# Two output linears in turn, and another order and another engine inside the first later attention

### What is the reference?

```python
def hybrid_layer(x, ...):
    h = rmsnorm(x, norm_mix)
    q_a, k_a, v_a, f_a, q_b, kv_b, g_b, gate_a, gate_b = split(h @ w_in)
    o_a = fox_attention(q_a, k_a, v_a, cumsum(log_sigmoid(f_a + b)))   # "fox": 8 heads, causal, with forget gates
    y_a = from_heads(o_a) @ w_o_fox
    kc, vc = compress_blocks(...)                                       # 31 compressed keys and values
    o_c, o_s, o_w = nsa_attention(q_n, kc, vc, ks, vs, kw, vw)          # compressed, "sel", "win"
    o_n = g[0] * o_c + g[1] * o_s + g[2] * o_w
    y_b = from_heads(o_n) @ w_o_nsa
    mixed = sigmoid(gate_a) * y_a + sigmoid(gate_b) * y_b
    x = x + mixed @ w_out
    h = rmsnorm(x, norm_mlp)
    return x + square(relu(h @ w_up)) @ w_down
```

### Which lines change?

It does five things in each of the two later layers.

- The first two output linears (`ph["out"][0]`, `[1]`) are computed in turn, chunk by chunk, each chunk waiting for `mix_split`; before, the first was done whole and then the second.
- At the start of the fox attention, VectorE scales the first two rows ahead of `attend` (right after their minima), TensorE transposes them before the scores of units 2 and 3, and the scores of units 4 to 7 come ahead of the transposition of units 2 and 3.
- At the end of it, TensorE computes the values of the last but one group before the scores of the next attention, and the last compressed transposition before the transposition of the last two units.
- ScalarE copies the last transposed compressed softmax (`compressed_keep(u0, 3)`) before the exponentials of the next attention instead of after two of them.
- The rounding of the fox output from bank 6 (`hi`) goes from ScalarE to VectorE, ahead of VectorE's own subtraction (`lo`).

```diff
@@ -554,11 +554,11 @@
                                           ident, start=True, stop=True)
                 mm.then_inc(norm_row, 1)
 
-            def linear_pair(ta, tb, ready, n=None):
+            def linear_pair(ta, tb, hi, lo, ready, n=None):
 
                 for c in range(DC):
-                    linear(ta, hn_hi, hn_lo, S, DC, ready, part=(c, c + 1))
-                    linear(tb, hn_hi, hn_lo, S, DC, part=(c, c + 1))
+                    linear(ta, hi, lo, S, DC, ready, part=(c, c + 1))
+                    linear(tb, hi, lo, S, DC, part=(c, c + 1))
                     if n is not None and c == 3:
                         norm_rows(n)
 
@@ -680,12 +680,17 @@
 
                 for g in range(8):
                     j = u0 + 4 * g
-                    if g:
+                    if g == 0:
+                        turn(j, u0)
+                        scores(j + 2, u0, freed)
+                    elif g == 1:
+                        scores(j, u0, freed)
+                        scores(j + 2, u0, freed)
+                        turn(j - 2, u0)
+                    else:
                         turn(j - 4, u0)
                         scores(j, u0, freed, 4)
                         turn(j - 2, u0)
-                    else:
-                        scores(j + 2, u0, freed)
                     if g % 2 == 0 and g:
                         compressed_turn(u0, g // 2 - 1)
                     if g >= 2:
@@ -693,10 +698,10 @@
                     if g % 2 == 0:
                         compressed_scores(u0, g // 2)
                 turn(un - 4, u0)
+                group_values(un - 8)
                 scores(un, u0, freed, 4)
+                compressed_turn(u0, 3)
                 turn(un - 2, u0)
-                compressed_turn(u0, 3)
-                group_values(un - 8)
                 pe.wait_ge(c_kept, TT * (LIN_OF[u0] + 1))
                 linear(gate_tiles[0], hn_hi, hn_lo, S, DC)
                 group_values(un - 4)
@@ -836,7 +841,7 @@
                 linear(t, mix_hi, mix_lo, S, DC, part=(4, DC))
             for t in OUT1[2:]:
                 linear(t, mix_hi, mix_lo, S, DC)
-            linear_pair(UP1[0], UP1[1], (norm_lo, 2 * DC), 2)
+            linear_pair(UP1[0], UP1[1], hn_hi, hn_lo, (norm_lo, 2 * DC), 2)
             for t in UP1[2:]:
                 linear(t, hn_hi, hn_lo, S, DC)
             for n, t in enumerate(DN1):
@@ -858,7 +863,7 @@
                             pe.wait_ge(cmp_full, 2 * l + tiles[jobs[i]][1] // 2 + 1)
                         linear_w1(jobs[i], 0)
                     elif i == 0:
-                        linear_pair(jobs[0], jobs[1], (norm_lo, DC * (3 + 2 * l)), 3 + 2 * l)
+                        linear_pair(jobs[0], jobs[1], hn_hi, hn_lo, (norm_lo, DC * (3 + 2 * l)), 3 + 2 * l)
                     elif i == len(jobs) - 1:
                         linear(jobs[i], hn_hi, hn_lo, S, DC, part=(0, 4))
                         pe.wait_ge(*took(ph["in"][1]))
@@ -923,12 +928,13 @@
                     if m == 0:
                         pe.wait_ge(o_lo, outputs_before(u1))
                     linear(nsa_, yn_hi, yn_lo, S, 4, base=4)
-                for n, t in enumerate(ph["out"]):
-                    linear(t, mx_hi, mx_lo, S, DC, (mix_split, DC * l) if n == 0 else None)
+                linear_pair(ph["out"][0], ph["out"][1], mx_hi, mx_lo, (mix_split, DC * l))
+                for t in ph["out"][2:]:
+                    linear(t, mx_hi, mx_lo, S, DC)
                 for half in range(2):
                     up = ph[f"up{half}"]
                     if half == 0:
-                        linear_pair(up[0], up[1], (norm_lo, DC * (4 + 2 * l)), 4 + 2 * l)
+                        linear_pair(up[0], up[1], hn_hi, hn_lo, (norm_lo, DC * (4 + 2 * l)), 4 + 2 * l)
                     for t in up[2 * (1 - half):]:
                         linear(t, hn_hi, hn_lo, S, DC)
                     for n, t in enumerate(ph[f"down{half}"]):
@@ -1037,21 +1043,19 @@
                         keep_turned(j - 3)
                     if g % 2:
                         compressed_exp(u0, g // 2)
+                    if g == 8:
+                        compressed_keep(u0, 3)
                     exp_row(j)
                     exp_row(j + 1)
                     if g:
                         keep_turned(j - 2)
                         keep_turned(j - 1)
-                    if g % 2 == 0 and g:
+                    if g in (2, 4, 6):
                         compressed_keep(u0, g // 2 - 1)
                     exp_row(j + 2)
-                    if g >= 2:
-                        round_output(j - 8)
                     exp_row(j + 3)
                 for g in range(1, 17):
                     j = un + 4 * (g - 1)
-                    if g == 1:
-                        round_output(un - 4)
                     keep_turned(j)
                     keep_turned(j + 1)
                     act.wait_ge(*took(gate_tiles[g - 1]))
@@ -1063,11 +1067,6 @@
                     if g < 16:
                         for u in range(j + 5, j + 8):
                             exp_row(u)
-
-            def round_output(j):
-                act.wait_ge(pv_done, outputs_before(j) + 1)
-                hi, _ = group_output(j)
-                A(hi, ps[6][:, 0:2 * P].rearrange("p (h n) -> p h n", n=P), ACT.Copy).then_inc(o_hi, 1)
 
             def compressed_exp(u0, t):
                 done = TT * LIN_OF[u0] + t
@@ -1407,12 +1406,11 @@
                                     ALU.mult).then_inc(p_scaled, 1)
 
             def write_output(j, hi, lo, n):
+                dve.wait_ge(pv_done, outputs_before(j) + 1)
                 src = ps[6][:, 0:n]
                 if len(hi.shape) == 3:
                     src = src.rearrange("p (h n) -> p h n", n=P)
-                if units[j][0] != "fox":
-                    dve.wait_ge(pv_done, outputs_before(j) + 1)
-                    V.tensor_copy(hi, src).then_inc(o_hi, 1)
+                V.tensor_copy(hi, src).then_inc(o_hi, 1)
                 dve.wait_ge(o_hi, outputs_before(j) + 1)
                 V.tensor_tensor(lo, src, hi.bitcast(f32), ALU.subtract).then_inc(o_lo, 1)
 
@@ -1433,7 +1431,8 @@
                     if g:
                         minima(j)
                     minima(j + 2)
-                    scale_rows(j)
+                    if g:
+                        scale_rows(j)
                     if g >= 2:
                         write_output(j - 8, *group_output(j - 8), 2 * P)
                     if g % 2 == 0 and g < 8:
@@ -1673,6 +1672,7 @@
                                                   par[0:NCMP, a_:a_ + P].rearrange("p (g d) -> p g d", g=2), ALU.add)
                         ins.then_inc(cmp_kept, 1)
                         minima(FIRST["fox", l])
+                        scale_rows(FIRST["fox", l])
                     if i < len(jobs) and tiles[jobs[i]][0] == "cp":
                         dve.wait_ge(blocks_done, filled(jobs[i]))
                         V.scalar_tensor_tensor(out=qa[:, tiles[jobs[i]][1], :], in0=ps[tiles[jobs[i]][4]][:, :], scalar=-0.125,
```

### What did one profiled run look like?

The page is one execution under the profiler, slowest core; times in us unless marked ns, Lnnn a source line. Parts: engine busy times, 40 slices in busy tenths (PEclk is TensorE's granted clock), DMA queues, the critical chain, the costliest instruction groups (busy, mean ns, idle before and its releaser), DMA issues.

```text
span 2234.1 us, 29900 instructions
## 1 busy us (share of the span) xinstructions
PE 2197.9 (98%) x11019; PEld 1749.9 (78%) x11019; DVE 1154.6 (52%) x1918; ACT 612.5 (27%) x1451; POOL 1496.3 (67%) x679
## 2 busy tenths in 40 slices
PE   8999999999999989999999999999999999999998
PEld 6876788888887857778888888878667788888886
DVE  8769667773353175557640243542655567411422
ACT  5247222221021165531220121111555512200210
POOL 7650687778875614449887788756334487887884
PEclk9999999999999999999999999999999999999999
DMA  5320233333333301113333333233111122333332
GB/s 192 111 76 1 76 94 95 101 98 102 105 94 113 113 29 53 52 57 97 92 104 94 94 100 98 85 113 113 58 39 58 58 85 88 101 103 95 95 97 73
DMA packets 54921, 195.79 MB, mean 88 GB/s; under 512 B 7312, under 2 KB 7312, under 8 KB 54544
## 3 DMA queue, kind: packets, MB, share of 16 engines
q1 hardware_dynamic: 52496, 187.85, 27.2%
q10 hardware_dynamic: 2304, 6.22, 0.8%
HBM read 191.82 MB, written 2.10 MB: 87 GB/s over the span
## 4 chain that ended last, share of the span: by engine, by line
PE 87%; DVE 7%; ACT 3%; issue 2%; DMA 0%; POOL 0%; SPq 0%; DVEq 0%
PE bank L491 25%; PE bank L493 25%; PE bank L492 25%; PE bank L616 3%; PE bank L606 3%; PE bank L653 1%; PE bank L507 1%; DVE t L1293 1%; ACT prow L1010 1%; PE bank L577 1%; PE bank L635 1%; DVE tmp L1757 1%; DVE prow L1406 1%; PE bank L656 1%; ACT pT L1022 1%
## 5 line engine op out<-in xcount | busy, mean ns | idle before, releaser
L436 POOL TENSOR_TENSOR w_hi<-w_raw,zero 128x1024 fp32r<-128x1024 f32 x336 | 651.9, 1940 | 685.8 <-PE bank L493 672.2
L439 POOL TENSOR_TENSOR w_lo<-w_raw,w_hi 128x1024 fp32r<-128x1024 f32 x336 | 845.5, 2516 | 26.3
L491 PE MATMUL bank<-hn_hi,w_hi 128*128 128x512 f32 x1632 | 648.6, 397 | 6.3 <-POOL w_lo L439 2.8
L493 PE MATMUL bank<-hn_hi,w_lo 128*128 128x512 f32 x1632 | 635.9, 390 | 0.0
L492 PE MATMUL bank<-hn_lo,w_hi 128*128 128x512 f32 x1632 | 635.6, 389 | 0.0
L491 PEld LDWEIGHTS bank<-hn_hi,w_hi 128*128 128x128 f32 x1632 | 306.5, 188 | 76.0 <-issue 4.8
L492 PEld LDWEIGHTS bank<-hn_lo,w_hi 128*128 128x128 f32 x1632 | 306.6, 188 | 64.6 <-issue 3.4
L493 PEld LDWEIGHTS bank<-hn_hi,w_lo 128*128 128x128 f32 x1632 | 306.3, 188 | 64.8
L491 PE MATMUL bank<-hid_hi,w_hi 128*128 128x512 f32 x688 | 267.7, 389 | 0.0
L493 PE MATMUL bank<-hid_hi,w_lo 128*128 128x512 f32 x688 | 267.6, 389 | 0.0
L492 PE MATMUL bank<-hid_lo,w_hi 128*128 128x512 f32 x688 | 267.6, 389 | 0.0
(11 more groups left out here) (294 smaller groups left out, 2664.2 us busy)
## 6 DMA issues: line engine op xcount, KB each, us to landing
w_raw<-wstream SPq DMA_DIRECT2D x352, 512.0 KB, 3.6
x<-xT SPq DMA_DIRECT2D x4, 512.0 KB, 7.8
out<-yout ACTq DMA_DIRECT2D x8, 256.0 KB, 2.2
mem_x<-memT SPq DMA_DIRECT2D x1, 1024.0 KB, 12.4
lnc<-lncount ACTq DMA_DIRECT2D x1, 1024.0 KB, 5.9
cs<-trig ACTq DMA_DIRECT2D x2, 512.0 KB, 4.3
par<-params ACTq DMA_DIRECT2D x1, 696.0 KB, 5.8
bc<-bconst ACTq DMA_DIRECT2D x1, 664.0 KB, 7.1
```

Of the source, the lines that this page charges most:

```text
L436: nc.gpsimd.tensor_tensor(w_hi[:, slot, :], w_raw[:, slot, :], zeros, ALU.add).then_inc(w_rounded, 1)
L439: nc.gpsimd.tensor_tensor(w_lo[:, slot, :], w_raw[:, slot, :], w_hi[:, slot, :].bitcast(f32), ALU.subtract).then_inc(w_split, 1)
L491: nc.tensor.matmul(ps[bank][:, 0:cols_], wh, a_h, start=c == 0, stop=False)
L493: mm = nc.tensor.matmul(ps[bank][:, 0:cols_], wl, a_h, start=False, stop=c == chunks - 1)
```

### What were the times without the change?

| | before |
|---|---|
| median of three runs | 2236.04 us |
| the profiled execution: its own time | 2235.87 us |
| its span in the trace | 2234.1 us |
| TensorE matmul busy | 2197.9 us (98%) |
| VectorE busy | 1154.6 us (52%) |
| ScalarE busy | 612.5 us (27%) |
| GpSimd busy | 1496.3 us (67%) |
| fox attention of the first such layer, 785.40 to 833.40 us: TensorE / VectorE / ScalarE busy | 42.04 / 39.53 / 33.03 us |
| the stretch of 150.60 us behind it: TensorE busy | 150.60 us |
| granted TensorE clock, whole run | 0.999 |

### What did the forecast say?

TensorE was taken to bound the kernel nearly everywhere. Terms of 1.0 + 0.4 + 1.3 + 1.3 = 4.0 us per layer, 8.0 us in two, gave 2228.0 us, taken as 2228.2, range 2225.6 to 2232.0.

### Did it help?

Run time stayed within half a per cent, down by 0.21%.

The changed kernel took 2231.63 us (median of 15 runs, 2231.12 to 2234.57), the kernel before 2236.93 us (15 runs, 2235.5 to 2237.3): ratio 0.9979, 95% interval 0.9972 to 0.9985. It is faster by about 5 us; 8 had been forecast. Its profiled execution took 2231.35 us with a span of 2229.6 us, 4.5 us less than the span before. The medians are further apart than the profiled executions because the runs of the kernel before fall into two groups, five from 2235.5 to 2236.04 us, the profiled one among them, and ten from 2236.78 to 2237.3 us.

The account below looks back on a forecast made before the run.

Parts of the forecast that it names:

- Moving the scaling of the first two rows forward: Start of the fox attention: scaling holds VectorE 0.55 us in the chain; moved into VectorE's idle time it gives about 0.4 us.
- The rounding on VectorE: Fox attention groups: a copy of about 0.4 us fits VectorE's idle 0.81 and 0.77 us; about 1.3 us over seven groups.
- The new order at the end: End of the fox attention: values ahead of the scores and an earlier cprobT copy start the gate linear about 1.3 us sooner.
- With the first two output linears taken chunk by chunk in turn: Output linears: fourteen chunks come before TensorE's wait for the last chunk of mx, which goes: 1.0 us per layer.
- What the stretches lose the kernel loses: Later layers' fox attention and before the output linears: all pieces lie on the path, with gapless TensorE work behind them.

### Why was the prediction right in the attention and wrong behind the output linears?

Forecast was a saving of 8 us, to 2228.2 us. Measured were 2231.63 us against 2236.93 us, a saving of 5.3 us by the medians and of 4.5 us between the two profiled executions. **The main cause of the faster time is the fox attention, which gives 3.18 and 3.40 us in the two layers; the main cause of the missing part is that taking two output linears in turn costs 1.97 us behind them in each layer.** With that part undone alone the kernel took 2229.63 us, 2.0 us less than with it; put alone into the kernel before, it took 2239.27 us against 2236.84 us.

- *Moving the scaling of the first two rows forward gives about 0.4 us.* The size is near, the cause is not shown: from the first scores to the first product with values took 15.61 and 15.40 us instead of 16.12 and 16.11, so 0.51 and 0.71 us, but TensorE's new order at the start lies in this stretch too, and no run undid one of them alone. The scaling was not the fixed 0.55 us that the forecast read: in the second layer of the kernel before it took 1.56 us, and at its new place it takes 1.45 us.
- *The rounding on VectorE fills idle time before the subtraction and gives about 1.3 us per layer.* Right in mechanism and size. Of the spacings between products with values the first stayed; then they shrank by 0.32 to 0.35 us in one kind of group and by 0.13 us in the other, where 0.3 and 0.1 had been forecast. With the rounding alone back on ScalarE, the five spacings in the middle took 27.52 us instead of 26.61 and the end 6.23 instead of 5.81: 1.33 us per layer.
- *The new order at the end gives about 1.3 us.* Right: with the old order alone (TensorE's and ScalarE's together) the end took 7.14 us instead of 5.81, 1.33 us.
- *With the first two output linears taken chunk by chunk in turn, TensorE has work in place of the wait for the last chunk of their input `mx`: 1.0 us per layer.* The wait went. The term was 0.42 us in the first layer, where the second linear now waits 0.6 us for its PSUM bank, and 1.31 us in the second layer, where no wait is left (64 chunks of 0.68 us are 43.52 us, the time of that stretch).
- *What the stretches lose the kernel loses, since the stretch behind each is TensorE work without gaps.* This is the step that failed. It holds behind the attention. Behind the output linears there is the next normalisation, whose sum TensorE needs after four chunks of two up linears. Before the change TensorE waited 0.21 us there: VectorE's chain was already what ended last. The prediction had counted no price for what the new order does to the engines that feed that point. Taking the output linears in turn was to give 1.0 us per layer; with the price it cost 1.55 us in the first layer and 0.65 us in the second.

TensorE's row at that point, of the kernel before:

```profile
1081.75 0.70 PE L519 MATMUL bank<-t,fc 128*128 128x512 f32 x1 [0.21 <-DVE t L1293]
```

What the new order does is this. Taken in turn, the two linears free their weight blocks together, at the end, in a ring of three. GpSimd stands idle for 6.00 us and then splits without pause, at 5.11 us a block (1043.88 to 1048.99 us, start to start), while TensorE uses one in 5.44 us; it does not catch up before the up linears. Before the change it paused 0.74 us in each block. The changed kernel's GpSimd rows:

```profile
1043.88 2.34 POOL L436 TENSOR_TENSOR w_hi<-w_raw,zero 128x1024 fp32r<-128x1024 f32 x1
1046.29 2.73 POOL L439 TENSOR_TENSOR w_lo<-w_raw,w_hi 128x1024 fp32r<-128x1024 f32 x1
1048.99 2.34 POOL L436 TENSOR_TENSOR w_hi<-w_raw,zero 128x1024 fp32r<-128x1024 f32 x1
```

VectorE's addition of two SBUF operands for the normalisation had begun in the pause and taken 0.68 us; now it lasts until just behind the end of the GpSimd operation, 2.84 us. Residual, rounding and last addition follow it, so the sum is ready 7.74 us after the start of the first up matmul (1072.28 to 1080.02 us) instead of 5.76 us (1075.94 to 1081.70 us). The 1.4 us in which TensorE waits for GpSimd's block lie within that time: without them it would have waited for VectorE. They are a second sign of the same late release, and were not an additional price.

Two runs bind this to GpSimd's pauses. With only two chunks of the second linear drawn forward, which fills the wait for `mx` and frees the first block well before the second, the kernel took 2226.69 us, 4.9 us less than the changed one. With the linears wholly in turn but half of GpSimd's `w_lo` work left out for ten blocks of each layer, it took 2227.36 us, and the loss was gone: 6.10 us from the first up matmul to the one behind the norm product, where the changed kernel had 8.34 and the kernel before 6.37. So it was not VectorE's own work on two outputs that come at once: they come at once in that run too. No run separates the two places where the lateness shows (VectorE's addition and TensorE's wait for the block); that VectorE's is the later one is read from the order of ends in the trace.

The rule is in the Trainium skill, "SBUF — State Buffer", section "Who interferes with whom": a VectorE instruction with two SBUF inputs contends with a GpSimd instruction that reads SBUF, and the one that comes second waits for the other to finish. The trace agrees: 0.68 us when begun in a pause, 2.84 us here when not, and 0.68 to 0.69 us at any time for the addition with a PSUM operand.

The pauses of 0.74 us and the wait of 0.21 us at the norm product stood in the trace before; the question that was not asked of them is what the later release of the first block does to GpSimd.

### What carries over to other kernels?

Before two pieces of work that each hold a ring buffer are interleaved, look at who refills the ring. If the refilling engine cannot make up the later release before the next point where everything meets (here it gained 0.33 us a block, 5.44 less 5.11 us, on a release that came 4.3 us later than with two chunks), the lateness is still there at that point, and it can come back through a third engine whose instructions wait for its. To fill a short wait, draw forward only as much work as the wait is long: two chunks in the place of eight kept the saving and removed the price (2226.69 against 2231.63 us). And a wait of 0.2 us for another engine's chain at the next meeting point is a sign that this chain has no slack: here a sum that came 1.98 us later cost 1.97 us. A saving ahead of it is not lost by such a wait: with two chunks the wait of 0.2 us was still there, and the saving counted.

### What did the runs show of the hardware?

The scaling that the change moves forward has an SBUF operand and an SBUF result, and its length depends on GpSimd's splitting of weights beside it. At its old place its two instructions took 0.55 us in the first layer, where GpSimd's operation ended at 790.02 us, 0.27 us after their start. In the second layer they took 1.56 us. VectorE, then GpSimd, of the kernel before:

```profile
1583.89 1.56 DVE L1406 TENSOR_SCALAR prow<-prow,cols 128x128 f32<-128x128 f32 x2
```

```profile
1582.83 2.35 POOL L439 TENSOR_TENSOR w_lo<-w_raw,w_hi 128x1024 fp32r<-128x1024 f32 x1
```

At the new place they took 1.45 us in both layers. In the profiled run with the rounding on ScalarE they took 3.49 us in the first layer. VectorE, then GpSimd, of that run:

```profile
784.09 3.49 DVE L1414 TENSOR_SCALAR prow<-prow,cols 128x128 f32<-128x128 f32 x2
```

```profile
783.18 2.40 POOL L439 TENSOR_TENSOR w_lo<-w_raw,w_hi 128x1024 fp32r<-128x1024 f32 x1
785.60 1.89 POOL L436 TENSOR_TENSOR w_hi<-w_raw,zero 128x1024 fp32r<-128x1024 f32 x1
```

Between these two GpSimd operations there was no pause (in the changed kernel's profile there were 0.35 us), and VectorE's second scaling got through only when the second of them ended, at 787.49 us. TensorE then stood still, and its granted clock fell. The stretches of that run (us; busy time and count of TensorE, its weight loads, VectorE, ScalarE, GpSimd; granted clock; DMA share and GB/s):

```profile
785.00:789.00 4.00, 1.92 (x9) 0.72 (x9) 3.20 (x4) 0.00 (x0) 3.90 (x3) 1.00 0.43 131
789.00:793.00 4.00, 4.00 (x17) 2.21 (x17) 1.89 (x6) 1.55 (x6) 0.91 (x1) 0.52 0.43 125
793.00:797.00 4.00, 4.00 (x14) 1.66 (x15) 2.69 (x11) 1.66 (x7) 0.00 (x0) 0.50 0.02 6
797.00:801.00 4.00, 3.66 (x20) 2.35 (x21) 3.61 (x15) 2.87 (x8) 0.00 (x0) 0.70 0.02 4
```

After 1.92 us of work in 4 us it ran for 8 us at 0.50 to 0.52, the lower of its two levels (1.2 instead of 2.4 GHz), and for a part of the next 4 us (0.70 on the mean), and the run took 2238.83 us against its kernel's median of 2233.98 us. Smaller dips, to 0.68 and 0.74 on the mean of 4 us, are in the profiled runs with the outputs not in turn and with two chunks only, at the same place in the second layer, where the start took 17.2 instead of 15.4 us. These starts are 1.8 us longer, and the two profiled runs are 1.6 and 2.0 us over their medians. The profiles of the two kernels with the old start show no dip, but only one execution of each was profiled, and over the whole run the granted clock of the kernel before was 0.999 in that execution and 0.997 in another one of 2238.3 us. Whether the new start makes such dips more frequent was not tried.
